# Row norms queued and placed piece by piece in VectorE's list of a decoder layer on eight cores

## The edit

In the attention stage, `ln` and the end of an "out" item no longer book a norm's pieces at once. They append it to a queue, `norms`. `norm_pieces`, called each time the planner looks for urgent work, takes the first norm of the queue and books its next piece only if VectorE's planned list ends by now (within 0.2 us), and only until 1 us (QUIET) before the planned end of the head; the next norm begins when the first has been booked whole. A new "ln" may start while at most one norm is in the queue; the rule that none starts in the 6 us (CLEAR) before a head's end is gone. `book`, the items and the instructions in them are as before; norms outside the attention stage are booked as before. Since the planner's clock, buffers and choices depend on when norms end, other items can change places too.

```diff
--- before.py
+++ after.py
@@ -470,7 +470,7 @@
                 at = 1e9
             if item[1:3] == (1, "oth"):
                 at = max(at, self.end_prologue + 8.0 + LANDS["row"])
-            if self.attention and self.head_ends - CLEAR < self.t:
+            if self.attention and len(self.norms) > 1:
                 at = 1e9
         if kind == "uh":
             at = max(at, d.get(("T", 0, "halo", 3), 1e9))
@@ -659,6 +659,9 @@
                 self.try_tailx()
         elif kind == "out" and item[3] == 1:
             _, s, tt, hf = item
+            if self.attention:
+                self.norms.append(["fin", (s, tt), 0, rd, 0.0])
+                return
             a = self.book("dve", rd, ("fin1", s, tt))
             b = self.book("pool", a + 0.2, ("rstd", "fin", s, tt), RSTD)
             t = self.book("dve", a, ("fin3", s, tt))
@@ -693,6 +696,9 @@
         self.take("row", tile, t)
         self.take("xn", tile, max(t, self.soonest("xn")))
         xfree = self.when.get(("xn", "free", self.held["xn"][tile][1]), 0.0)
+        if self.attention:
+            self.norms.append(["ln", tile, 0, t, xfree])
+            return
         a = self.book("dve", t, ("ln1",) + tile)
         b = self.book("pool", a + 0.2, ("rstd", "ln") + tile, RSTD)
         c = self.book("dve", a, ("ln3",) + tile)
@@ -773,8 +779,45 @@
         t = self.book("dve", t + 0.2, ("E3", j, hp))
         self.after.append((t + 0.2, "ET", j, hp))
 
+    def norm_pieces(self):
+
+        while self.norms and self.t < self.head_ends - QUIET:
+            n = self.norms[0]
+            what, key, stage, at, xfree = n[:5]
+            spans = self.lines["dve"].spans
+            at = max(at, spans[-1][1] if spans else 0.0, self.t - 0.2)
+            if at > self.t + 0.2:
+                return
+            if stage == 0:
+                a = self.book("dve", at, (what + "1",) + key)
+                n[4] = max(xfree, 0.0)
+                n.append(self.book("pool", a + 0.2, ("rstd", what) + key, RSTD) + 0.15)
+                n[2:4] = [1, a]
+            elif stage == 1:
+                a = self.book("dve", at, (what + "3",) + key)
+                n[2:4] = [2, max(a, n[5])]
+            elif what == "fin":
+                a = self.book("dve", at, ("fin4",) + key)
+                self.release("row", ("out",) + key, self.issue_dma(a, ("outst",) + key, 3.0))
+                self.norms.pop(0)
+            elif key[1] != "own":
+                end = self.book("dve", max(at, xfree), ("ln4",) + key)
+                self.release("row", key, end)
+                self.done[("xn",) + key] = end + 0.2
+                self.norms.pop(0)
+            elif stage == 2:
+                a = self.book("dve", at, ("ln4",) + key)
+                n[2:4] = [3, max(a, xfree)]
+            else:
+                self.by[("ln5",) + key] = "dve"
+                end = self.book("dve", at, ("ln5",) + key)
+                self.release("row", key, self.issue_dma(end - 0.6, ("hst",) + key, 3.0))
+                self.done[("xn",) + key] = end + 0.2
+                self.norms.pop(0)
+
     def urgent(self):
 
+        self.norm_pieces()
         for a in sorted(self.after):
             if a[0] > self.t:
                 break
@@ -840,6 +883,7 @@
 
     def run(self):
         self.spent = 0.0
+        self.norms, self.head_ends = [], 1e9
         self.force = False
         self.act_less = -0.2
         self.book("dve", 24.0, ("start",))
@@ -933,6 +977,10 @@
                 self.t += 0.05
         self.values(prev)
         self.attention_end = self.t
+        self.head_ends = 1e9
+        while self.norms:
+            self.norm_pieces()
+            self.t += 0.05
         self.act_less = -0.2
         self.attention = False
         self.bank_at.update({4: self.done["acc"] + 0.3, 5: self.done["acc"] + 0.3})
@@ -987,7 +1035,7 @@
                 self.book("sp", t, item, 0.45)
 
 
-MEM_AT, RSTD, CLEAR = 110.0, 1.4, 6.0
+MEM_AT, RSTD, QUIET = 110.0, 1.4, 1.0
 
 LOOK, PART_MM, SLACK, AHEAD_MAX, LATE_MAX, BEHIND_MAX, ACT_LESS = 6, 2, 0.2, 3.0, 0.5, 3.0, 0.2
```

## The program it belongs to

```python
BATCH, SEQ, D_MODEL = 4, 8192, 1024          # DIFF_HEADS = 8, MEM_LEN = 256
def layer_norm(x, g, b):
    mu = jnp.mean(xf, axis=-1, keepdims=True)
    var = jnp.mean(jnp.square(xf - mu), axis=-1, keepdims=True)
    y = (xf - mu) * lax.rsqrt(var + LN_EPS) * g + b
...
    h = layer_norm(x, ln_in_g, ln_in_b)
    proj = jnp.einsum('bsd,de->bse', h, w_in)          # split into 9 parts
    o_pool = pool_branch(u) * silu(pool_z)             # windows 2/4/8/16
    att = a1 @ v - lam * (a2 @ v)                      # causal, ALiBi, 8 heads x 2 maps
    o_diff = rms_norm(att, diff_norm_g) * (1 - lam_init) * silu(diff_z)
    o_mem = softmax(mq @ mk.T) @ mv * silu(mem_z)      # 4 heads
    merged = sum_n sigmoid(gates_n + b_gate) * (o_n @ w_branch[n])
    return layer_norm(ALPHA * h + merged @ w_out, ln_out_g, ln_out_b)
```

## Where the time went without the edit

| | |
|---|---|
| time, median of 3 runs | 2538.53 us (2536.33 to 2540.99) |
| the profiled execution | 2537.03 us, span of its slowest core 2535.5 us |
| spans of the eight cores | 2525.7 to 2535.5 us |
| TensorE matmul (PE) busy | 2164.4 us, 85% |
| ScalarE (ACT) busy | 1737.3 us, 69% |
| VectorE (DVE) busy | 1116.6 us, 44% |
| GpSimd (POOL) busy | 502.3 us, 20% |
| rstd on GpSimd, L1913 | 100 of mean 1454 ns |
| granted TensorE clock, mean | 0.936 |
| chain that ended last | PE 68%; DVE 9%; issue 8%; ACT 5%; DMA 4%; POOL 3% |

### Profiler output for the unedited kernel

The page is one execution under the profiler, slowest core; times in us unless marked ns, Lnnn a source line. Parts: engine busy times, 40 slices in busy tenths (PEclk is TensorE's granted clock), DMA queues, the critical chain, the costliest instruction groups (busy, mean ns, idle before and its releaser), DMA issues.

```text
span 2535.5 us, 66078 instructions; the slowest of 8 cores (2525.7 to 2535.5 us)
## 1 busy us (share of the span) xinstructions
PE 2164.4 (85%) x22232; PEld 1084.0 (43%) x22232; DVE 1116.6 (44%) x1851; ACT 1737.3 (69%) x2090; POOL 502.3 (20%) x436
## 2 busy tenths in 40 slices
PE   4675778799888997899978999989989988998974
PEld 2342344444444444444434444444444444444442
DVE  5263372732474236733275425355542264244204
ACT  2353575688667776677757677867788857878880
POOL 2131131322121112211122112122121121122102
PEclk9777889899999998899989999999999999999977
DMA  8687788887664456444644555455734553464440
GB/s 213 125 170 180 183 188 198 191 187 155 202 184 115 111 145 205 148 116 119 195 135 128 156 155 163 110 147 156 221 105 116 167 154 96 115 180 122 117 127 34
DMA packets 411563, 382.56 MB, mean 151 GB/s; under 512 B 251952, under 2 KB 318896, under 8 KB 405040
## 3 DMA queue, kind: packets, MB, share of 16 engines
q1 hardware_dynamic: 403824, 352.08, 49.3%
q0 software_dynamic: 7424, 26.25, 7.2%
HBM read 336.45 MB, written 83.76 MB: 166 GB/s over the span
## 4 chain that ended last, share of the span: by engine, by line
PE 68%; DVE 9%; issue 8%; ACT 5%; DMA 4%; POOL 3%; SPq 1%; DVEq 0%; ACTq 0%; POOLq 0%
PE ps L1243 41%; PE ps L1316 13%; PE ps L1284 9%; ACT sb_pt L1505 4%; PE ps L1295 1%; POOL sb_mvr L1913 1%; PE ps L1348 1%; DMA sb_kbuf<-ktd 1%; DMA ktd<-sb_sto 1%; PE ps L1338 1%; DVE sb_stt L1553 1%; DVE sb_fb L1823 1%; PE ps L1288 1%; DVE sb_stt L1555 1%; DMA sb_small<-small 1%
## 5 line engine op out<-in xcount | busy, mean ns | idle before, releaser
L1505 ACT ACTIVATE sb_pt<-ps,sb_small 128x1024 bf16<-128x1024 f32 (+3 forms) x1604 | 1461.0, 962 | 564.6 <-PE ps L1284 260.9
L1243 PE MATMUL ps<-sb_xTt,sb_wr 128*128 128x512 bf16 x2592 | 655.7, 386 | 48.3 <-DVE sb_rm L1758 12.1
L1316 PE MATMUL ps<-sb_vbuf,sb_pt 128*128 128x65 bf16 x10580 | 486.1, 198 | 43.6 <-DVE sb_maps L1623 28.7
L1316 PEld LDWEIGHTS ps<-sb_vbuf,sb_pt 128*128 128x128 bf16 x10580 | 391.3, 100 | 207.2 <-issue 203.4
L1284 PE MATMUL ps<-sb_QX,sb_kbuf 32*128 32x512 bf16 (+3 forms) x1600 | 290.7, 358 | 102.3 <-ACT sb_pt L1505 75.8
L1243 PEld LDWEIGHTS ps<-sb_xTt,sb_wr 128*128 128x128 bf16 x2592 | 228.3, 99 | 285.4 <-issue 88.9
L1284 PE MATMUL ps<-sb_QT,sb_kbuf 32*128 32x512 bf16 (+3 forms) x1608 | 290.5, 356 | 63.9 <-ACT sb_pt L1505 53.1
L1831 DVE SCALAR_TENSOR_TENSOR sb_fb<-sb_fb,ps 128x512 f32<-128x512 f32 x192 | 131.9, 687 | 345.0 <-PE ps L1243 258.1
L1913 POOL TENSOR_TENSOR sb_mvr<-sb_mvr,sb_expo 128x1 f32<-128x1 f32 x100 | 145.4, 1454 | 598.4 <-DVE sb_mvr L1561 593.2
L1243 PE MATMUL ps<-sb_xT,sb_wr 128*128 128x512 bf16 x768 | 200.8, 400 | 5.8 <-DVE sb_sto L1459 1.4
L1284 PEld LDWEIGHTS ps<-sb_QX,sb_kbuf 32*128 32x128 bf16 x1600 | 80.8, 91 | 268.8 <-issue 266.4
(11 more groups left out here) (127 smaller groups left out, 2176.2 us busy)
## 6 DMA issues: line engine op xcount, KB each, us to landing
sb_wr<-wbf_cb SPq DMA_DIRECT2D x412, 256.0 KB, 3.3
sb_kbuf<-ktd SPq DMA_DIRECT2D x218, 128.0 KB, 3.5
sb_vbuf<-vd SPq DMA_DIRECT2D x218, 128.0 KB, 4.4
sb_wbr<-wbf_br SPq DMA_DIRECT2D x64, 384.0 KB, 3.7
sb_row<-x_own SPq DMA_DIRECT2D x32, 512.0 KB, 6.3
hres<-sb_row SPq DMA_DIRECT2D x32, 512.0 KB, 5.7
sb_row<-x_oth SPq DMA_DIRECT2D x32, 512.0 KB, 5.9
sb_wv<-wbf_out SPq DMA_DIRECT2D x16, 1024.0 KB, 7.8
```

The source lines that it names most:

```text
L1243: ins = e.matmul(bank(k, n), lhsT=pairs[i][0], rhs=pairs[i][1], start=(i == 0), stop=(i == len(pairs) - 1))
L1316: ins = e.matmul(ps[:, a0:a0 + VCOL], lhsT=pt[:, t.kt % 2, c * 512 + qb * 128:c * 512 + (qb + 1) * 128], rhs=vb[:, kv, :], start=(s.first ...
L1505: e.activation(out=pt[:, par, :].rearrange("p (c q) -> p c q", c=2)[:, :, t.lo:t.hi], in_=ps[:, 2 * par * 512:(2 * par + 2) * 512].rearran ...
```

## On the chip

Faster: a run takes 3.3% less time than it did.

The changed kernel took 2453.69 us (median of 4 runs, 2449.96 to 2456.86), against 2539.76 us for the kernel before in the same comparison: a ratio of 0.9665, 95% interval 0.9643 to 0.9687.

A forecast was written before the change was run, and what follows sets the result against it. The prediction took TensorE to bound the kernel between 100 and 2400 us; 14 us and 5 us freed make 19 us, less 9 us given back, leaving 10 us: about 2529 us, 8 times in 10 between 2512 and 2546.

The forecast's parts named there:

- 110 us of TensorE's waits for ScalarE's exponentials: Between 100 and 2400 us, TensorE waits 110.1 us for ScalarE's exponentials; read from the profile, with no saving in the sum.
- the 28.7 us of waits for the first VectorE step at a head's end: At heads' ends, 12 waits of 2.4 us for VectorE shrink to about 1.2 us, freeing 14 us.
- 5 us would go elsewhere: Of the other 66 us of small VectorE waits, perhaps a sixth (11 us) is norms; half gone, 5 us.
- The 19 us: Total of less waiting for VectorE: 14 us at heads' ends plus 5 us from other small waits.
- 9 us off: Given back: TensorE meets ScalarE sooner; queued norms lose overlap and release row buffers later, delaying transposes and projections; 9 us.
- The strongest rival: Norms served singly land later; five of eight periods drain 3 us longer, early loads add 5 us: 2549 us; slower, chance 0.20.

## Review

### Why the prediction was wrong

The prediction had the direction and a part of the cause, and was too small by a factor of more than eight: 10 us forecast, 86 us measured.

- **Main cause, missed.** The prediction read 110 us of TensorE's waits for ScalarE's exponentials and gave them no term in its sum. They were no fixed limit of the attention: over the whole run they fell by more than a quarter, from 128.9 to 92.7 us, with ScalarE's work as before. The cause is the order in which the planner wrote TensorE's instructions. Only two PSUM banks serve the side work of the attention stage. A norm whose pieces stand next to each other on VectorE can keep both full for 4 to 5 us in the plan; the planner then has no side work that it may issue, and the hole is written into TensorE's list. With the norms cut to 16 of 1024 columns, so that nearly nothing was left of their length on the chip, the instruction order of before took 2492 us and that of after 2445 us: 46 us of the 86 us are the order. In the first, the waits put down to ScalarE stayed at 140.8 us on core 5; in the second they were 93.6 us. Planning only the side work's VectorE items, the emptying of these banks among them, as if norms took no time moved the order of before to 2445 us too. So a good part of the waits put down to ScalarE were places where side work was missing. That the banks held it back is seen in the plan: of the idle time in TensorE's planned list, 230 us before and 123 us after are gaps in which an item of side work lacked nothing but a free bank. The planner's own clock, which needs no chip, already ended the attention 70.6 us earlier; the prediction did not use it.

- **The waits for VectorE, right in kind, too small in size.** The step was: the 28.7 us of waits for the first VectorE step at a head's end would halve, and 5 us would go elsewhere, 19 us in all. The 28.7 us fell to 3.2 us instead of 14 us. And shortening the norms alone, in unchanged lists, took about 50 us off the kernel before (2542 to 2492 us) and 8 us off the changed one (2454 to 2445 us), so that some 42 us of the gain are norms no longer holding TensorE up at run time. The 19 us were worked out from the total of each wait as the profile names its last releaser. TensorE's idle gaps of over 0.3 us that lie inside a norm piece, which fell from 57.3 to 17.5 us on core 5, are nearer to the size.

- **The clock, not in the sum at all.** TensorE was busy 2163.2 us before and 2134.6 us after for the same 22232 matmuls on core 5, 28.6 us less. The granted clock there fell below its full level of 2.4 GHz, all but once to 1.2 GHz, 41 times before, for 322 us in all, and 25 times after, for 278 us; its mean rose from 0.936 to 0.944. An estimate from the two means and the spans: the lower clock took (1 - 0.936) x 2528.3 = 162 us before and (1 - 0.944) x 2444.0 = 137 us after, 25 of the 28.6 us. This is not a third cause beside the other two but a part of what each of them is worth: the idle time itself fell by 55.7 us (365.1 to 309.4 us), and 55.7 + 28.6 is the 84.3 us by which core 5's span shrank. The rate is not fixed: short norms in unchanged lists took 23.7 us off the busy time (2163.2 to 2139.5 us) and 18.3 us off the idle time of core 5, and the new order on top of them 7.3 us (to 2132.2 us) and 51.8 us. Why, the runs don't show. The Trainium skill, "TensorE: Matmul & The Clock Gate", "A second HAM failure mode: psum-queue depth-cycling", tells of a kernel in which frequent short idle times between groups of matmuls let the clock swing between the two levels; this trace agrees, with the 41 and 25 falls above and 365.1 and 309.4 us of idle time.

- **Taken off without a row.** The prediction took 9 us off because TensorE would meet ScalarE sooner and norms would end later. The first did not come: the waits for ScalarE fell. The second did, but only at the start: the stretch up to the end of slot 0 became 17 us longer on core 5 (208 to 225 us). TensorE's transposes waited 7.4 us for norms on VectorE between 100 and 230 us, where before there was no such wait among the large ones, and 14.6 us for values that had to be stored first. Waits of PE after, 100 to 230 us, slowest core (total us, times, longest; sb_vbuf holds values, sb_QX queries, sb_xn normalised rows):

```profile
PE ps L1364 <- DMA sb_vbuf<-vd: 14.6, 3, 8.6
PE ps L1332 <- DMA sb_QX<-sb_QT: 14.5, 1, 14.5
...
PE ps L1396 <- DVE sb_xn L1760: 7.4, 2, 4.7
```

  From there to the last head the run was 102 us shorter (2262 to 2160 us on core 5), so the loss is small beside the gain. The two kernels that kept the queue, one with whole blocks and one with pieces in any gap, ended slot 0 at 225 and 221 us on core 5; with short norms the changed kernel did so at 213 us and the one before at 208 us. So the loss comes with queued norms and mostly with their length. That the queue's one-at-a-time rule causes it was not tried by itself.

- **The strongest rival** (norms served one at a time end later, five of eight slots drain 3 us longer and the early loads cost 5 us, 10 us slower in the end) named this loss correctly in kind, and was wrong that it would recur: slot 1 took as long as before, and slots 2 to 7 became 5 to 37 us shorter.

- **What of the change did it.** Starting norms only in quiet time but as whole blocks took 2500 us, a ratio of 0.9839. Pieces booked one by one, but in any gap, took 2466 to 2483 us, a ratio of 0.9731. Both together took 2454 us, 0.9665. Splitting carries the larger part (about 68 us by itself, against 42 us for quiet time by itself); the two are not to be added, and how much the quiet-time rule adds on top of splitting is not settled, since the intervals overlap (0.9675 to 0.9787, and 0.9643 to 0.9687).

### What to carry to other kernels

Where a program fixes the order of an in-order engine ahead of time, a long item on another engine costs twice: at run time, and as a hole that the planner writes into the list because it saw a buffer blocked. A wait for engine A ends at A but may be there because the filler that should cover it was held up by engine B; before counting such a wait as a limit, look whether side work stands beside it, and what holds its buffers. Cut long background items into pieces where short items free scarce buffers, here two PSUM banks, and count the clock with the holes: besides 55.7 us of idle time, 28.6 us of busy time went, though at no fixed rate (18.3 us of idle time with 23.7 us of busy time when only the norms were shortened, 51.8 with 7.3 us when only the order changed). And where a planner with a clock of its own writes the lists, run it on both versions before forecasting: here it showed 70.6 of the 86 us.

### What the runs showed of the hardware

The exponent on GpSimd, one column of 128 values, took a median of 1506 ns before and 560 ns after. Before and after, one line of each trace (xcount: duration ns min/median/max, first and last start):

```profile
L1913 POOL TENSOR_TENSOR sb_mvr<-sb_mvr,sb_expo x100: 537/1506/2003, 8.8 to 2526.1; 128x1 f32<-128x1 f32 x100
```

```profile
L1961 POOL TENSOR_TENSOR sb_mvr<-sb_mvr,sb_expo x100: 539/560/1522, 6.9 to 2444.4; 128x1 f32<-128x1 f32 x100
```

The operation is the same. Its 100 records can be sorted by whether one of VectorE's centrings (1.28 us, with two inputs of 1024 float32 a partition) was running when the exponent began. Before, that was so for 92, with a median of 1507 ns; the other 8 took 599 ns. After, it was so for 32, with 1507 ns; the other 68 took 551 ns. And with centrings of 16 columns in the lists of before, 90 of the 100 on core 5 began beside one, and their median was 549 ns: only beside a long centring is the exponent slow. In before's trace the exponent begun at 1301.86 lasted 1.50 us beside the centring begun at 1301.66; in after's, the one begun at 1258.78 lasted 0.55 us, as the head-end step had taken the centring's place. The Trainium skill, "GPSIMD Engine Reference", "1. Specifications", says that GpSimd shares its interfaces to SBUF with VectorE and contends with its instructions that have two SBUF inputs; the medians of 1507 and 551 ns agree. The 51 us of GpSimd's busy time that went this way (501.3 to 450.0 us on core 5) were not what TensorE waited for directly; what they gave through earlier ends of norms was not measured apart.
